# Weights copied to bf16 inside DRAM ahead of their first use, instead of being stored back from the weight ring

### Which function is being tuned?

```python
h = x                                             # (8, 4096, 1024) float32
for layer in range(2):
    f = swiglu(rms_norm(h, ...), w_gate, w_up, w_down)     # 1024 -> 2816 -> 1024
    h = h + 0.5 * rms_norm(f, ...)
    hn = rms_norm(h, norm_mix[layer, 0])
    m = rglru_mixer(hn, ...) if layer % 2 == 0 else swa_sink_attention(hn, ...)
    h = h + rms_norm(m, norm_mix[layer, 1])
    f = swiglu(rms_norm(h, ...), w_gate, w_up, w_down)
    h = h + 0.5 * rms_norm(f, ...)
# swiglu(x) = (silu(x @ w_gate) * (x @ w_up)) @ w_down
```

### What was edited?

Every piece except those of stage 0 of the first two tiles is loaded from its bf16 copy, also by the first tile that uses it. The copy is made by a casting DMA from DRAM to DRAM on GpSimd's queue, issued at the place in TensorE's order where the piece 28 places earlier is first used, with at most 16 copies under way. The stores from the ring are gone, and with them the ring's wait for them. The load waits for its copy. The input of tile 1 is asked for once the second half of tile 0's has landed.

```diff
+NCOPY = 16
+COPY_LEAD = 28
...
-        wkept = [sem(f"w_kept{i}") for i in range(NWS)]
+        copied = [sem(f"w_copied{i}") for i in range(NCOPY)]
...
+        from_copy = [not opening(key[-2], key[-1]) for key in pieces]
+        copy_no = {}
+        copy_at = {}
         for n, key in enumerate(pieces):
...
+            if from_copy[n] and key[:-2] not in copy_no:
+                copy_no[key[:-2]] = len(copy_no)
+                copy_at.setdefault(first_use[max(n - COPY_LEAD, 0)], []).append(key[:-2])
...
-        store_at = {}
-        for n in range(len(pieces)):
-            if keeps[n]:
-                store_at.setdefault(first_use[max(n - 3, 0)], []).append(n)
...
                 q.wait_ge(piece_freed[last][0], piece_freed[last][1])
-                if keeps[last]:
-                    q.wait_ge(wkept[slot], kept_value[last])
-            if from_kept[n]:
-                m = kept_by[pieces[n][:-2]]
-                q.wait_ge(wkept[piece_slot[m]], kept_value[m])
-                src = kept
+            if from_copy[n]:
+                m = copy_no[pieces[n][:-2]]
+                q.wait_ge(copied[m % NCOPY], 16 * (m // NCOPY + 1))
+                src = copy
...
+        def copy_piece(q, name):
...
+            src, copy, cols = piece_source(name)
+            m = copy_no[name]
+            if m >= NCOPY:
+                q.wait_ge(copied[m % NCOPY], 16 * (m // NCOPY))
+            q.e.dma_start(out=copy[:, 0:cols], in_=src[:, 0:cols]).then_inc(copied[m % NCOPY], 16)
...
+            mine += [(pe_order[at][0], 2, ("copy",), 0, copy_at[at]) for at in sorted(copy_at)]
...
                 if s:
-                    sp.wait_ge(per[0]["xn"], 8)
+                    sp.wait_ge(xland[0][1], 16)
...
-            mine += [(pe_order[at][0], 0, ("store",), store_at[at]) for at in sorted(store_at)]
```

More of the change, by code:

```diff
@@ L354, in in_order, with opening @@
     return sorted(out, key=lambda x: x[:3] + x[4:])
-def unstored(k, st):
+def opening(k, st):
     return k < 2 and st == 0
@@ L597, in piece_source @@
             return wmix[r], bmix[r], (1024 if key[0] == "lg" else 2048)
[L600 to L604, removed]
-        for n, key in enumerate(pieces):
[L606 to L613, removed]
+        from_copy = [not opening(key[-2], key[-1]) for key in pieces]
+        copy_no = {}
+        copy_at = {}
+        for n, key in enumerate(pieces):
+            if from_copy[n] and key[:-2] not in copy_no:
+                copy_no[key[:-2]] = len(copy_no)
+                copy_at.setdefault(first_use[max(n - COPY_LEAD, 0)], []).append(key[:-2])
         landed_on = []
@@ L616, in build_program @@
         for n in range(len(pieces)):
-            s_ = (wback if from_kept[n] else wcast)[piece_slot[n]]
+            s_ = (wback if from_copy[n] else wcast)[piece_slot[n]]
             land_count[s_.name] = land_count.get(s_.name, 0) + 16
             landed_on.append((s_, land_count[s_.name]))
-        store_at = {}
-        for n in range(len(pieces)):
-            if keeps[n]:
-                store_at.setdefault(first_use[max(n - 3, 0)], []).append(n)
         def pe_program(pe):
@@ L1154, in load_piece @@
         def load_piece(q, n):
-            src, kept, cols = piece_source(pieces[n][:-2])
+            src, copy, cols = piece_source(pieces[n][:-2])
             slot = piece_slot[n]
@@ L1179, in pool_program @@
             pool.wait_ge(boot_pool, 4)
+            assert not any(from_copy[:NWS])
             for n in range(NWS):
@@ L1186, in pool_program @@
             mine += [(pe_order[min(at + 1, len(pe_order) - 1)][0], 0, ("load",), 0, free_at[at]) for at in sorted(free_at)]
+            mine += [(pe_order[at][0], 2, ("copy",), 0, copy_at[at]) for at in sorted(copy_at)]
             for _, _, u, part, loads in sorted(mine, key=lambda x: x[:2]):
+                if u[0] == "copy":
+                    for name in loads:
+                        copy_piece(pool, name)
+                    continue
                 for n in loads:
-                    if n < len(pieces) and not from_kept[n]:
+                    if n < len(pieces) and not from_copy[n]:
                         load_piece(pool, n)
@@ L1239, in sp_program @@
                 for n in weights:
[L1240 to L1244, removed]
+                    if n < len(pieces) and from_copy[n]:
                         load_piece(sp, n)
@@ L1258, in sp_program @@
                                    in_=xT3[:, 4 * h:4 * h + 4, k * T:(k + 1) * T]).then_inc(xland[s][h], 16)
-            for i in range(NWS):
-                sp.wait_ge(wkept[i], 16 * kept_count[i])
             for s in range(2):
```

### What does the profiler show before the change?

One profiled execution on the slowest core, in us unless ns is written; L12 is line 12 of the kernel. 1 busy time (PEld: TensorE's weight loads), 2 busy tenths in 40 slices (PEclk: granted clock), 3 DMA queues, 4 the chain that ended last, 5 costly groups with the idle time before them and its releaser, 6 DMA issues.

```text
span 4679.6 us, 76114 instructions; the slowest of 8 cores (4654.1 to 4679.6 us)
## 1 busy us (share of the span) xinstructions
PE 4526.6 (97%) x24512; PEld 2066.0 (44%) x24512; DVE 2537.7 (54%) x5125; ACT 1906.7 (41%) x3773; POOL 772.9 (17%) x829
## 2 busy tenths in 40 slices
PE   6999999988999999999999999999999999999998
PEld 2444444443444444444444444444444444444443
DVE  4566526664436763557535666276653666536652
ACT  2456314543127541355314662144521546225441
POOL 1220102452010000044100000022400000004140
PEclk9999999999999999999999999999999999999999
DMA  8999988699984444444646444445375545443554
GB/s 153 167 187 231 239 216 214 152 250 225 228 202 145 149 154 142 157 128 158 197 140 175 156 139 158 136 150 176 113 208 145 171 149 155 147 153 121 165 152 122
DMA packets 256176, 786.87 MB, mean 168 GB/s; under 512 B 27056, under 2 KB 27312, under 8 KB 255792
## 3 DMA queue, kind: packets, MB, share of 16 engines
q1 hardware_dynamic: 210144, 649.34, 43.2%
q0 software_dynamic: 45648, 132.67, 18.7%
HBM read 782.94 MB, written 114.82 MB: 192 GB/s over the span
## 4 chain that ended last, share of the span: by engine, by line
PE 81%; DMA 11%; DVE 4%; issue 2%; ACT 1%; POOL 1%; SPq 0%; DVEq 0%; ACTq 0%; POOLq 0%
PE psall L655 56%; PE psall L677 21%; DMA W<-wdn 3%; DMA W<-wgu 2%; PE psall L750 1%; DMA outT<-X 1%; DMA X<-xT 1%; DMA bdn<-W 1%; DMA bgu<-W 1%; PE psall L632 1%; PE psall L712 1%; DMA W<-bgu 1%; PE psall L772 1%; DVE BIG L1067 1%; DVE HY L1067 1%
## 5 line engine op out<-in xcount | busy, mean ns | idle before, releaser
L655 PE MATMUL psall<-XN,W 128*128 128x512 bf16 x12864 | 2855.5, 380 | 37.2 <-DMA W<-bgu 14.7
L655 PEld LDWEIGHTS psall<-XN,W 128*128 128x128 bf16 x12864 | 1250.8, 98 | 1541.0 <-issue 77.3
L677 PE MATMUL psall<-BIG,W 128*128 128x512 bf16 x5632 | 1247.3, 380 | 16.3 <-DMA W<-wdn 16.3
L793 ACT ACTIVATE SG<-psall 128x512 f32<-128x512 f32 x704 | 417.8, 596 | 1402.4 <-PE psall L655 1344.9
L677 PEld LDWEIGHTS psall<-BIG,W 128*128 128x128 bf16 x5632 | 543.4, 98 | 669.5 <-issue 32.5
L1011 DVE SCALAR_TENSOR_TENSOR SG<-SG,psall 128x512 f32<-128x512 f32 x704 | 478.0, 684 | 580.8 <-ACT SG L793 579.4
L1016 DVE TENSOR_TENSOR BIG<-SG,psall 128x512 bf16<-128x512 f32 x704 | 478.8, 685 | 299.8 <-PE psall L655 296.0
L501 POOL TENSOR_TENSOR X<-FB,X 128x512 f32<-128x512 f32 x120 | 152.5, 1272 | 2053.6 <-DVE FB L1029 2052.2
L801 ACT ACTIVATE FB<-psall 128x512 f32<-128x512 f32 x256 | 152.5, 596 | 809.8 <-PE psall L677 809.8
L975 DVE TENSOR_SCALAR NR<-psall 128x128 f32<-128x128 f32 x96 | 27.7, 288 | 832.4 <-PE psall L632 832.4
L1045 DVE SCALAR_TENSOR_TENSOR XN<-X,PV,psall 128x512 bf16<-128x512 f32 x336 | 231.2, 742 | 28.0 <-PE psall L696 28.0
(11 more groups left out here) (118 smaller groups left out, 2914.9 us busy)
## 6 DMA issues: line engine op xcount, KB each, us to landing
W<-bgu SPq DMA_DIRECT2D x572, 512.0 KB, 4.3
W<-bdn SPq DMA_DIRECT2D x416, 352.0 KB, 3.2
W<-bmix SPq DMA_DIRECT2D x147, 512.0 KB, 4.0
W<-wgu POOLq DMA_DIRECT2D x132, 512.0 KB, 13.5
bgu<-W SPq DMA_DIRECT2D x88, 512.0 KB, 12.2
W<-wdn POOLq DMA_DIRECT2D x96, 352.0 KB, 10.6
bdn<-W SPq DMA_DIRECT2D x64, 352.0 KB, 9.8
X<-xT SPq DMA_DIRECT2D x16, 1024.0 KB, 17.3
```

The lines of the kernel that those rows point to most:

```text
L655: ins = pe.e.matmul(PS[b], lhsT=w[:, col + kc * 128:col + (kc + 1) * 128], rhs=src[:, kc, :], start=(kc == 0), stop=(kc == NCH - 1))
L677: ins = pe.e.matmul(PS[b], lhsT=w[:, f * 128:(f + 1) * 128], rhs=A[s][:, j, :], start=(j == 0), stop=(j == NFF - 1))
L793: a(out=SG[s][:, j % 2, :], in_=PS[b], func=AF.Tanh, scale=0.5).then_inc(p["tanh"], 1)
```

### What were the times without the change?

| | us |
|---|---|
| measured, 3 runs: lowest, median, highest | 4688.9, 4769.26, 4937.24 |
| profiled execution: its time, its span on the slowest core | 4681.22, 4679.6 |
| TensorE busy (PE), mean granted clock | 4526.6 (97%), 0.991 |
| PE waits for weight DMAs, all, all before 1500 us | 53.5 |
| PE idle in 0 to 117 us, 117 to 1521 us, 1521 to 4680 us | 37.8, 67.0, 48.7 |
| DMA share in 0 to 1400 us, by queue: GpSimd's, SyncE's | 56.2%, 35.6% |

### Did it help?

The edit cost 8.4% of the run time.

The changed kernel takes 1.0843 times the time of the kernel before, with a 95% interval of 1.082 to 1.0867: 5084.1 us against 4688.9 us, the lowest of five runs each. Some executions of either kernel run with one die at a lower clock and take longer; the times and ratios in this document are those of the others.

A forecast was written before the change was run, and what follows sets the result against it. The prediction took TensorE to bound the kernel. From 4681 us it took 11 (earlier input), 35 (stalls) and 15 (clock) and added 40 (building the lead), giving 4660 us, between 4575 and 4785.

The forecast's parts named there:

- the DMA's work as hardly changed: First pass over the weights: a new piece is copied and loaded twice instead of cast, stored and reloaded, with hardly changed work.
- a copy the price of a cast: GpSimd's queue: a DRAM-to-DRAM copy was taken to cost the same as a cast, some 3 us of all 16 engines.
- The other side: First pass: a copy costs twice a cast, 177 copies add some 500 us, 5000 us or more; slower by over 2%: 0.20.
- The lead: Opening casts and second stream's opening: some 28 copies are 84 us of DMA work, about half hidden, leaving plus 40 us.
- 35 us of stalls: First pass: copies made 28 pieces ahead give back 35 of TensorE's 53.5 us of waits for weights.
- 15 us of clock: After the first pass's stalls: copies made ahead smooth them and win back 15 us of lost clock.
- Asking earlier for the second stream's input: Second stream's opening: its input, asked for about 15 us earlier, removes the 11.3 us wait for opening squares, minus 11 us.

### Why was the prediction wrong?

The change was forecast to end within 2% of the kernel before, at 4660 us with 4785 us as the upper bound. It took 8.4% longer than the kernel before, 5084.1 us against 4688.9 us.

**The main cause: in the first pass, where the DMA was already nearly full, the change puts a third more bytes through HBM for every new weight piece.** Before, a new 512 KB piece cost a cast into SBUF (1.049 MB read) and a store (0.524 MB written). Now it costs a copy (1.049 MB read, 0.524 MB written) and one more load (0.524 MB read). The trace has this as 84.9 MB more HBM reads. With each transfer run by itself on all 8 cores, a cast took 3.31 us, a store 1.51, a copy 4.79 and a load 1.70. So the copy costs as much as the cast and the store did, the load comes on top, and a piece costs 6.49 us of DMA time in place of 4.82. The 177 pieces are worth 155 of 512 KB, which makes 259 us. With each copy made to wait for TensorE's progress and cut into rows of 4 KB, the kernel stood 241 us above the kernel before (4942.11 against 4700.93 us). With 53 of the 177 copies left out of that kernel, whose loads then read the copy of another piece, it fell by 178 us, to 4764.56 us; by the prices it was 225 us less DMA work. So extra DMA work went into the time at some four fifths. By HBM bytes, read and written, the three kernels go in the same order: 897.76 MB and 4700 us before, 909.17 MB and 4764.56 us, 982.70 MB and 4942.11 us.

**The step that failed.** The prediction took the DMA's work as hardly changed, because one transfer in the list replaced another, and gave a copy the price of a cast, some 3 us. The cast's price was about right (3.31 us); the copy took 4.79 us, 1.45 times as long. The prediction counted transfers, and transfers run without any computation, each kind alone and copies or casts beside loads, went by HBM bytes, at 308 to 348 GB/s for a core. The best evidence among them is that 32 casts with a load each (154.1 us, 1.573 MB a pair) took as long as 32 copies (153.2 us, also 1.573 MB). Full stretches of the kernels themselves stand at the same rates: 316 GB/s of HBM bytes from 340 to 600 us before, 344 GB/s from 690 to 800 us of the changed kernel. "HBM Reference" of the Trainium skill (section "Specifications (TRN2)") gives about 358 GB/s for each core when both of a pair are streaming; the highest rate here, 348 GB/s for stores, is 3% under it and the others are 8 to 14% below. By that figure alone the extra 0.524 MB of 155 pieces would be an estimate of 227 us.

**The other side.** The prediction named a dearer copy as the way to be wrong, with twice a cast and 5000 us or more. The kind of cost was right and its excess over a cast was less than half of that (1.45 times, not 2), but it had been treated as a tail, with 0.20 for slower by over 2%. That the measured 5084.1 us fit its "5000 us or more" is partly luck: it had 500 us for the copies, the prices give 259, and much of the rest came from bursts and packets, which it didn't have. In the profile before, the DMA share of the first 1400 us was 0.92 on the mean, between 0.83 and 1.04 in all windows of 117 us but one (0.66). There most of any extra DMA work goes into the time, so this term deserved a bound before all others.

**The lead.** Building the lead was priced at 40 us, and copies made ahead were to give 35 us of stalls and 15 us of clock back. None came back. The 40 us rested on slack that wasn't there: from 117 to 234 us the kernel before already had a DMA share of 1.00. By 585 us its TensorE had done 2784 matmuls, and that of the changed kernel 1983. The copies weren't made 28 pieces ahead at all: GpSimd runs through its list until its next other task, and nothing tied a copy to TensorE's progress, so after its last addition it asked for 27 in 57 us. A lead of 12 in place of 28 gave 5101.03 us (a single time), with the bursts still there. With each copy made to wait for TensorE's place in the order, the ratio fell from 1.0843 to 1.0551. Before, the wait for a free ring slot had done that pacing: GpSimd waited 669.7 us for TensorE's matmuls before its casts. The changed kernel's copies waited only for other copies, 130.9 us.

**Packets.** The prediction didn't look at how two queues share an engine. A copy of a contiguous 512 KB piece went out as 16 data packets of 32 KB, and a load as 128 of 4 KB. In a window of copies beside loads, run alone, 679 packets of one queue and 678 of the other went through, with 11.11 MB and 2.48 MB. In the changed kernel, 512 KB loads took 71.6 us to land in 690 to 800 us, and TensorE was busy 46.21 of 117 us from 702 on. "DMA: Bandwidth & Descriptors" of the Trainium skill (section "Queues, rings and completion order") says that each engine takes queues in turn and switches only after a whole packet; the equal counts agree with it. Cutting the copies into rows alone brought the ratio to 1.0668. With the copies paced, rows were worth 8 us by the lowest times (4949.94 against 4942.11 us), less than the 39 us over which the three times with large packets spread.

**The clock.** Busy time rose by 73.2 us for the same matmuls. In 702 to 819 us, with TensorE idle for 71 us, the mean granted clock was 0.68, between the full 2.4 GHz and the half of it. The prediction had only clock to win back. This term is taken as no cause of its own: the granted clock was low where TensorE stood still, and 1.00 after the first pass.

**What was right.** Asking earlier for the second stream's input was priced at 11 us. Put alone into the kernel before, it gave a ratio of 0.9972 (0.9957 to 0.9986), some 13 us, and TensorE no longer stood still at 60 to 70 us.

Together, by lowest times: of the 8.4% (395 us), 5.1 points are there with the copies paced and in rows (241 us, where the prices give 259 and the earlier input had given 13 back), and 3.3 points, some 155 us, are bursts and packets, with the lost clock in both. That 241 and 259 lie so near is in part chance, as extra work showed at four fifths elsewhere: with 53 copies left out, the prices leave 34 us of extra work and the kernel stood 65 us above the kernel before. What stays open is how far the 308 to 348 GB/s are HBM's own limit. No run had fewer cores at work, so the rates could also be those of the DMA engines with an HBM write at the end. Against that speak the stores, which write to HBM at 348 GB/s, and the equality of a cast with a load and a copy.

### What carries over to other kernels?

Where a stretch of the profile shows a full DMA, price a change of transfers in HBM bytes read and written, and not in transfers. Here the first user of a piece had taken its weights from the cast, and only the store had gone to HBM; with the detour through DRAM it had to read them once more. A prefetch issued by an engine with an in-order list is only as well paced as the waits in front of it; a limit on how many are under way is no pacing. And before DRAM-to-DRAM copies share the engines with urgent loads, look at the packets: here contiguous copies came in packets of 32 KB, and the loads got one packet of 4 KB for each of them.

### What did the runs show of the hardware?

- A DRAM-to-DRAM casting copy of 512 KB (bf16) took 4.79 us in 32 KB packets and 4.85 us in 4 KB rows, so its price hardly hangs on the packets. A cast into SBUF took 3.31 us, a load 1.70 and a store 1.51, with 8 of each under way on all 8 cores.
- While both queues had work, they got equal numbers of packets through, whatever their size: 679 to 678 with copies in 32 KB packets beside loads, 3599 to 3599 with copies in rows.
- A DMA share of 1.0 tells little of the bytes that the queues count. It stood at 0.97 to 1.04 at 144 GB/s and at 250 GB/s. The queues count a cast or a copy once, by its bf16 bytes; with what it reads and writes in HBM counted, two such stretches of 235 and 135 GB/s come to 316 and 344 GB/s.
